# Two more prefetched weight slots, the residual summed during the routing, and the first expert's tokens taken by halves

### What is the reference?

```python
# 256 tokens, D = 1024, fp32 throughout
x = x + merged @ w_out                          # residual, kept transposed
h = rms_norm(x, norm_ffn)
p = softmax(h @ router)                         # 256 x 16
for e in range(16):                             # each expert takes its 32 best tokens
    g, idx = top_k(p[:, e], 32)
    t = h[idx]
    y = (silu(t @ w_gate[e]) * (t @ w_up[e])) @ w_down[e]
    x[idx] += g[:, None] * y
out = rms_norm(x, norm_final)
```

### What does the change do?

The experts' cycle of slots goes from twenty to twenty-two: a further place of the arena, and the residual's own tile once the residual has been added into PSUM. The two arena chunks of the tail are issued when the residual is final, the third when the normed tokens have been read, the fourth when the residual has been summed. The residual is now summed between the two routing transposes (with an identity followed by zeros as the first right side, which also clears the bank) and no longer behind experts 0 to 3; the separate zeroing matmuls go. The token transposes use three banks in place of four, so that banks 4 to 7 are free for the residual, and the last of the four groups of transposes comes behind the transposes of the affinities. The first product of each group of four experts waits for the gathered tokens by halves (four of eight 128-row pieces). Small tiles move: several into the rows where the last gain was; the gain now lands in a buffer of gathered tokens, and its load is issued at the thirteenth expert and not behind the first gather. The result is written to slot 0 in place of the residual's tile. Two semaphores are merged into others.

```diff
@@ -38,7 +38,7 @@
 SLOTS = 6
 TPC = 16
 AHEAD = 9
-BEHIND_BRANCH, BEHIND_W_OUT = 3, 2
+BEHIND_BRANCH, BEHIND_W_OUT = 3, 4
 EXTRA = AHEAD + BEHIND_BRANCH + BEHIND_W_OUT
 LEVELS = 6
 HALF = P // 2
@@ -226,16 +226,17 @@
 NORMED = {"scaled_ffn0": 8, "ffn0": 18, "gate0": 26, "scaled_kv": 27, "kv": 37, "mix1": 45, "keys": 53, "scaled_ffn1": 61, "ffn1": 71,
           "gate1": 79, "scaled_mix2": 80, "mix2": 90, "ffn2": 98, "out": 106}
-ZEROED = {"pad": 1, "stage": 3, "pool_in": 4, "scan": 6, "inverse": 8, "keys": 12, "pool": 14, "experts": 15}
+ZEROED = {"pad": 1, "stage": 3, "pool_in": 4, "scan": 6, "inverse": 8, "keys": 12, "pool": 14, "experts": 16}
 QK_V = {"sq": 0, "var": 5, "normed": 9, "rotated": 9, "roped": 15, "keys": 16}
 QK_PE = {"v": 0, "sum": 1, "rot": 4, "half": 9}
-QK_A = {"v": 1, "rsqrt": 2}
+QK_A = {"v": 1, "rsqrt": 2, "yb": 2}
+BOTH = {"weights": 1, "sum": 2}
 FIRST_A = {"tanh_c": 1, "ln_lambda": 2}
 FIRST_V = {"silu": 1, "decay_consts": 2}
 REL = {"sum": 1, "row": 2}
 LATE = {"consts": 32, "bias_out": 48, "final_gain": 64}
 LN_SUM = {"mean": 1, "var": 2, "bonus": 3, "g": 4}
-ROUTE_PE = {"sum": 2, "aff": 3, "place": 4}
+ROUTE_PE = {"sum": 2, "aff": 3, "residual": 4, "place": 5}
 ROUTE_V = {"bias": 1, "aff": 2, "place": 3, "select": 4}
...
@@ -331,7 +332,9 @@
         self.gain = sbuf("norm_gain", KD)
         self.silu_c = sbuf("silu_c", KD)
         rows = sbuf("silu_c_copies_modulation_rows_rstd", D)
-        self.silu32, self.mod_rows, self.rstd, self.final_gain = rows[:, 0:T], rows[:, T:3 * T], rows[:, 3 * T:4 * T], rows[:, :]
+        self.silu32, self.mod_rows, self.rstd = rows[:, 0:T], rows[:, T:3 * T], rows[:, 3 * T:4 * T]
+        self.act_, self.hid_e, self.hidT, self.ye = [rows[:, j * T:(j + 1) * T] for j in range(4)]
+        self.eye_zeros = rows[:, 0:4 * P]
         self.y_stat = sbuf("sums_of_the_last_norm", 5 * NT)
         self.rstd_x = sbuf("rstd_of_the_residual", T)
         n = (nc.sbuf_bytes_remaining // 4 - 64) if not callable(nc.sbuf_bytes_remaining) else nc.sbuf_bytes_remaining() // 4 - 64
@@ -407,12 +410,12 @@
             self.gates.append(area[:, keep + j * T:keep + (j + 1) * T])
         keep += (24 - N_EARLY) * T
         self.slots = [self.ring[:, j * n_slot:(j + 1) * n_slot] for j in range(SLOTS)]
-        at = [end - n_slot for end in ends[:-1]]
+        at = [end - n_slot for end in ends[:-2]]
         free = [x for x in at if x >= n or x + n_slot <= gate0 and x >= keep + (KD + 2) * T]
         last = [x for x in at if x < keep + KD * T]
         branch = [x for x in at if x not in free + last]
-        assert (len(free), len(branch), len(last)) == (AHEAD, BEHIND_BRANCH, BEHIND_W_OUT - 1), (free, branch, last)
-        self.slots += [whole[:, x:x + n_slot] for x in free + branch + last] + [self.hT_[:, :]]
+        assert (len(free), len(branch), len(last)) == (AHEAD, BEHIND_BRANCH, BEHIND_W_OUT - 2), (free, branch, last)
+        self.slots += [whole[:, x:x + n_slot] for x in free + branch + last] + [self.hT_[:, :], self.xT_[:, :]]
         self.experts_end = min(at)
         a = Arena(area, n, keep)
@@ -427,7 +430,7 @@
         self.pooled = tiles(a.take(4 * T), T)
         self.pbuf2, self.ptb2, self.stat2 = [[a.take(k) for _ in range(NBUF)] for k in (T, NT * P, 4)]
-        self.yg = self.xT_
+        self.yg = self.slots[0]
         a = Arena(area, n)
         self.htok_ = a.take(NT * D)
@@ -435,17 +438,15 @@
         self.htok = tiles(self.htok_, D)
         self.sel = a.take(NT * EXPERTS * CAP)
         self.xg = [a.take(KD * BATCH * CAP) for _ in range(2)]
+        self.final_gain = self.xg[0]
         self.sq8 = area[:, NT * D:NT * D + KD * T]
+        self.g4, self.comb = area[:, a.at:a.at + NT * P], area[:, a.at + NT * P:a.at + NT * P + T]
+        self.wk, self.mk, self.ps_ = [a.take(T)[0:EXPERTS, :] for _ in range(3)]
+        assert a.at <= self.experts_end
+
+        a = Arena(self.mod[:, :], 112)
         self.aff, self.post, self.st = a.take(NT * EXPERTS), a.take(NT * EXPERTS), a.take(6 * NT)
-        self.wk, self.mk, self.ps_ = [a.take(T)[0:EXPERTS, :] for _ in range(3)]
         self.m8 = a.take(8)[0:EXPERTS, :]
-        self.zeros = a.take(P)
-        assert a.at <= self.experts_end
-
-        a = Arena(area, n, a.at)
-        self.g4 = a.take(NT * P)
-        self.act_, self.hid_e, self.hidT, self.ye, self.comb = [a.take(T) for _ in range(5)]
-        assert a.at <= self.experts_end
     def col(self, name, j=0, n=1):
         a = COLS[name][0] + j
...
@@ -1236,23 +1237,41 @@
+    def token_flips(t):
+
+        for c in range(4):
+            ins = flip(B[t % 3][:, c * P:(c + 1) * P], hT[:, 4 * (t % 2) + c, t // 2 * P:(t // 2 + 1) * P])
+        ins.then_inc(s.h_flip, 1)
+
+    def residual_sum(j):
+
+        for a in range(NT):
+            for i in range(2):
+                tokens, at = m.xT[:, 2 * j + i, a * P:(a + 1) * P], a * T + i * P
+                if at == 0:
+                    ins = mm(B[4 + j][:, :], tokens, m.eye_zeros, True, False)
+                else:
+                    ins = mm(B[4 + j][:, at:at + P], tokens, ident, False, False)
+        return ins
+
     e.wait_ge(s.xT, 8 * NORM_FFN2 + KD)
+    for t in range(3):
+        token_flips(t)
+    e.wait_ge(s.root, NORM_FFN2 + 1)
+    e.wait_ge(s.zeroed, ZEROED["experts"])
+    residual_sum(0)
+    e.wait_ge(s.route_v, ROUTE_V["aff"])
     for j in range(NT):
-        for q in range(2):
-            for c in range(4):
-                ins = flip(B[2 * j + q][:, c * P:(c + 1) * P], hT[:, 4 * q + c, j * P:(j + 1) * P])
-            ins.then_inc(s.h_flip, 1)
-    e.wait_ge(s.route_v, ROUTE_V["aff"])
-    e.wait_ge(s.root, NORM_FFN2 + 1)
-    for j in range(NT):
-        ins = flip(B[4][0:EXPERTS, j * P:(j + 1) * P], m.aff[:, j * EXPERTS:(j + 1) * EXPERTS])
+        ins = flip(B[3][0:EXPERTS, j * P:(j + 1) * P], m.aff[:, j * EXPERTS:(j + 1) * EXPERTS])
     ins.then_inc(s.route_pe, 1)
-    e.wait_ge(s.zeroed, ZEROED["experts"])
+    e.wait_ge(s.h_tok, 1)
+    token_flips(3)
     for j in range(1, 4):
-        mm(B[4 + j][:, :], m.zeros, m.xT_[:, 0:512], True, False)
+        ins = residual_sum(j)
+    ins.then_inc(s.route_pe, 1)
     e.wait_ge(s.route_v, ROUTE_V["place"])
     for j in range(NT):
-        ins = flip(B[4][:, j * EXPERTS:(j + 1) * EXPERTS], m.ps_[:, j * P:(j + 1) * P])
+        ins = flip(B[3][:, j * EXPERTS:(j + 1) * EXPERTS], m.ps_[:, j * P:(j + 1) * P])
     ins.then_inc(s.route_pe, 1)
     def gather(g, k, out):
@@ -1265,29 +1284,32 @@
     e.wait_ge(s.route_v, ROUTE_V["select"])
     e.wait_ge(s.h_tok, 2 * NT)
     for half in range(2):
+        if half:
+            e.wait_ge(s.route_v, ROUTE_V["select"] + 1)
         for k in range(4):
             ins = gather(0, 4 * half + k, B[2 + half][:, k * P:(k + 1) * P])
         ins.then_inc(s.x_sum, 1)
-    def quarters(bank, name, lhs):
+    def quarters(bank, name, lhs, before_k=lambda k: None):
         for k in range(KD):
+            before_k(k)
             for j in range(4):
                 w = feed.tile(name, k, 2 * j, 2)
                 if (k, j) == (KD - 1, 3):
                     return mm(bank[32 * j:32 * j + 32, 0:QW], lhs(k), w, False, True)
                 fed(bank[32 * j:32 * j + 32, 0:QW], lhs(k), w, k == 0, k == KD - 1)
-    e.wait_ge(s.route_v, ROUTE_V["select"] + 1)
-    mm(B[4][:, :], m.zeros, m.xT_[:, 0:512], True, False)
     for x in range(EXPERTS):
         g, y = x // BATCH, x % BATCH
         xg = [m.xg[g % 2][:, k * P + y * CAP:k * P + (y + 1) * CAP] for k in range(KD)]
-        if y == 0:
-            e.wait_ge(s.x_out, 2 * g + 2)
         if x:
             e.wait_ge(s.e_act, x)
-        quarters(B[0], f"exp_gate{x}", lambda k: xg[k]).then_inc(s.e_gate, 1)
+
+        def tokens(k):
+            if y == 0 and k % 4 == 0:
+                e.wait_ge(s.x_out, 2 * g + k // 4 + 1)
+        quarters(B[0], f"exp_gate{x}", lambda k: xg[k], tokens).then_inc(s.e_gate, 1)
         e.wait_ge(s.g4, x + 1)
         if x:
             e.wait_ge(s.e_hidT, x)
@@ -1317,10 +1339,6 @@
             for k in range(4):
                 ins = gather(g + 1, 4 * (y - 1) + k, B[3][:, k * P:(k + 1) * P])
             ins.then_inc(s.x_sum, 1)
-        if x < 4:
-            for a in range(NT):
-                for i in range(2):
-                    mm(B[4 + x][:, a * T + i * P:a * T + (i + 1) * P], m.xT[:, 2 * x + i, a * P:(a + 1) * P], ident, False, False)
 def scalar_program(e, m, s, dram):
@@ -1669,7 +1687,7 @@
         act(m.sq8[:, n * T:(n + 1) * T], xT[:, n, :], ACT.Square).then_inc(s.square, 1)
         if n == 0:
             e.preload_act_table(ACT.Sqrt)
-    load(AHEAD + BEHIND_BRANCH + SLOTS)
+    load(AHEAD + BEHIND_BRANCH + SLOTS, AHEAD + BEHIND_BRANCH + SLOTS + 1)
     e.wait_ge(s.sumsq, NORM_FFN2)
     for j in range(NT):
         ins = act(m.st[:, j:j + 1], B[4 + j][:, 0:1], ACT.Sqrt, scale=1.0 / D, bias=m.col("eps"))
@@ -1682,8 +1700,10 @@
     for j in range(NT):
         for q in range(2):
```

(41 more changed lines are left out.)

### Where does the old version spend its time?

One profiled execution on the slowest core, in us unless ns is written; L12 is line 12 of the kernel. 1 busy time (PEld: TensorE's weight loads), 2 busy tenths in 40 slices (PEclk: granted clock), 3 DMA queues, 4 the chain that ended last, 5 costly groups with the idle time before them and its releaser, 6 DMA issues.

```text
span 1703.0 us, 25517 instructions
## 1 busy us (share of the span) xinstructions
PE 1497.7 (88%) x11156; PEld 1134.0 (67%) x11156; DVE 568.9 (33%) x1257; ACT 270.4 (16%) x662; POOL 66.9 (4%) x96
## 2 busy tenths in 40 slices
PE   7999999999999999999887899999987666666655
PEld 3687888888788888888665677887854232233222
DVE  2466544444245111146736633324220000000001
ACT  2142100001231000002323323221110000000001
POOL 0041000000000000000111012000000000000000
PEclk7999999999999999999999999999998877777786
DMA  9745687877335444443100001334979999999996
GB/s 394 302 149 222 272 315 278 340 289 265 137 103 226 169 157 160 150 148 132 43 26 26 26 27 50 125 123 149 395 295 420 421 420 420 419 420 419 420 420 259
DMA packets 57774, 405.92 MB, mean 238 GB/s; under 512 B 6200, under 2 KB 8504, under 8 KB 9152
## 3 DMA queue, kind: packets, MB, share of 16 engines
q1 hardware_dynamic: 53120, 384.06, 57.3%
q10 hardware_dynamic: 4544, 20.24, 3.0%
HBM read 403.21 MB, written 1.06 MB: 237 GB/s over the span
## 4 chain that ended last, share of the span: by engine, by line
PE 67%; DMA 25%; DVE 5%; ACT 1%; issue 0%; POOL 0%; SPq 0%; ACTq 0%; DVEq 0%; POOLq 0%
PE bank L504 66%; DMA arena<-weights 16%; DMA weight_ring<-weights 5%; DMA normed_T<-weights 4%; DVE arena L1733 3%; PE bank L511 1%; ACT arena L1331 1%; DVE arena L1739 1%; DVE arena L1736 1%; DVE ies_modulation_rows_rstd L2206 0%; DMA arena<-x 0%; POOL arena L2443 0%; ACT L1331 0%; DVE arena L2148 0%; DVE arena L2144 0%
## 5 line engine op out<-in xcount | busy, mean ns | idle before, releaser
L504 PE MATMUL bank<-normed_T,weight_ring 128*128 128x256 f32 x2528 | 579.1, 384 | 7.8 <-ACT arena L1331 5.7
L504 PEld LDWEIGHTS bank<-normed_T,weight_ring 128*128 128x128 f32 x2528 | 474.3, 191 | 85.5 <-ACT arena L1331 11.5
L504 PE MATMUL bank<-arena 64*64 64x64 f32 (+7 forms) x5350 | 415.1, 352 | 107.3 <-DMA arena<-weights 71.0
L504 PEld LDWEIGHTS bank<-arena 64*64 64x64 f32 (+5 forms) x5350 | 261.9, 147 | 260.0 <-DMA arena<-weights 108.2
L504 PE MATMUL bank<-arena,weight_ring 128*128 128x256 f32 (+1 forms) x1568 | 348.7, 381 | 3.2 <-DVE arena L1739 3.2
L504 PEld LDWEIGHTS bank<-arena,weight_ring 128*128 128x128 f32 x1568 | 296.7, 191 | 44.1 <-issue 3.6
L1331 ACT ACTIVATE arena<-bank 128x256 f32<-128x256 f32 (+3 forms) x320 | 116.3, 371 | 1054.3 <-PE bank L504 707.7
L1739 DVE SCALAR_TENSOR_TENSOR arena<-arena,bank 128x256 f32<-128x256 f32 x137 | 57.7, 421 | 499.0 <-PE bank L504 251.5
L504 PE MATMUL bank<-weight_ring,arena 128*32 128x256 f32 (+1 forms) x896 | 82.0, 455 | 33.7 <-DMA weight_ring<-weights 30.6
L504 PEld LDWEIGHTS bank<-weight_ring,arena 128*32 128x32 f32 (+1 forms) x896 | 33.0, 126 | 76.1 <-DMA weight_ring<-weights 41.3
L1739 DVE SCALAR_TENSOR_TENSOR arena<-weight_ring,silu_c,arena 128x1024 f32<-128x1024 f32 x63 | 80.8, 1283 | 2.1 <-DVE arena L1739 0.4
(11 more groups left out here) (131 smaller groups left out, 529.2 us busy)
## 6 DMA issues: line engine op xcount, KB each, us to landing
weight_ring<-weights SPq DMA_DIRECT2D x240, 1024.0 KB, 6.3
arena<-weights SPq DMA_DIRECT2D x116, 1024.0 KB, 27.4
arena<-weights ACTq DMA_DIRECT2D x13, 1024.0 KB, 23.8
normed_T<-weights SPq DMA_DIRECT2D x8, 1024.0 KB, 29.1
arena<-packed ACTq DMA_DIRECT2D x1, 2720.0 KB
arena<-bias_by_distance ACTq DMA_DIRECT2D x2, 1024.0 KB, 15.8
arena<-x SPq DMA_DIRECT2D x1, 1024.0 KB, 5.0
normed_T<-weights ACTq DMA_DIRECT2D x1, 1024.0 KB, 4.8
```

The lines of the kernel that those rows point to most:

```text
L504: return e.matmul(out, lhsT, rhs, start=start, stop=stop, skip_group_check=True)
```

### How fast was the old version?

| | |
|---|---|
| time, median of 3 executions | 1704.87 us (1701.92 to 1706.51) |
| time of the profiled execution | 1704.78 us |
| its span | 1703.0 us |
| mean granted TensorE clock | 0.932 |
| TensorE matmul, weight load busy | 1497.7 us (88%), 1134.0 us (67%) |
| VectorE, ScalarE, GpSimd busy | 568.9, 270.4, 66.9 us |
| DMA packets | 405.92 MB, mean 238 GB/s |
| DMA in the last twelve of 40 slices (42.6 us each) | 395 295 420 421 420 420 419 420 419 420 420 259 GB/s |

### What was predicted before the run?

The prediction took the kernel to be bound by the weight stream (DMA engines full at 420 GB/s); terms -5.0, -1.5, -0.8, +0.4 and +1.3 summed to -5.6 us, giving 1699.3 us, range 1696.5 to 1703.5.

### Faster or slower?

The edit hardly moved the run time (-0.44%).

The changed kernel takes 1696.59 us, median of 6 executions (1692.63 to 1697.34), against 1703.39 us for the kernel before beside it (1701.37 to 1706.79). The ratio is 0.9956 with a 95% interval of 0.9945 to 0.9967, so 7.5 us less (5.6 to 9.4) on 1704.87 us. Faster, and by more than the forecast -5.6 us, which is just the near end of that interval. The profiled execution was the fastest of the six (1692.63 us, span 1690.8 us), so its 12.2 us against the span before are more than the change is worth.

The account below looks back on a forecast made before the run.

Parts of the forecast that it names:

- Two more chunks fetched while the DMA engines idle: Ahead of the first freed slot's refill: two more chunks fetched in the idle stretch, -5.0 us if issued by about 1242.
- TensorE stays at full clock in the gather: In the gather: with the residual in TensorE's idle time ahead, full clock and 3.9 us instead of 5.47, -1.5 us.
- The first product no longer waits for the second half of the tokens: At the first gate product: no 0.8 us wait for the second half's copy and the zeroing, -0.8 us.
- The residual may delay the placing: Between the routing transposes: about 4.9 us of residual matmuls in a hole about that long may delay the placing, +0.4 us.
- The last gain's load leaves the idle stretch for the full stream: The 0.5 MB load, issued in the idle stretch at 1246.88 before, now falls into the full stream, +1.3 us.
- The change takes 4.6 us of TensorE work out of the experts' loop: Behind experts 0 to 3: the matmuls taken out there were off the path; no term in the sum.
- The other way that was feared: At the last chunk: waiting for the furthest-behind DMA engine, plus placing delayed some us, ends near 1708 us; slower: chance 0.05.

### Why the forecast had the direction and the mechanism, but too small a gain

**The main cause.** The kernel's end is set by the stream of expert weights, which runs at 420 GB/s from the first slot that an expert frees to the last chunk. The change has two chunks of 1 MB fewer to fetch behind that moment, and the moment comes 2.5 us earlier, counted from the end of the norm ahead of the routing (1.6 us by TensorE's clock in the gather, 0.8 us by a wait that went). With the slots put back to twenty, the stretch from the first refill to the last chunk was 440.3 us, with twenty-two 435.3 us: 5.0 us for two chunks, 2.5 us each. Two more kernels with twenty slots had 440.3 and 440.4 us, one more with twenty-two 435.3. The time rose from 1696.6 to 1699.2 us by medians, by the ratios 3.2 us with an uncertainty of about 2.6, which holds the 5.0.

**Step by step.** The prediction summed five terms to -5.6 us; measured was -7.5 us (5.6 to 9.4 less).

- *Two more chunks fetched while the DMA engines idle, -5.0 us.* Right: -5.0 in the traces.
- *TensorE stays at full clock in the gather, since the residual's sums fill its idle time, -1.5 us.* Right. With the residual put back behind the experts, in the kernel with the slots back at twenty, the granted clock fell to 0.51, the lower level of 1.2 GHz, after TensorE had been idle for 2.36 us, and the first refill came 1.6 us later. The Trainium skill, "TensorE: Matmul & The Clock Gate", section "What's actually happening", says that the throttled state is the default and that activity releases it. The trace agrees: 1.00 with the residual's matmuls ahead of the gather, 0.50 to 0.63 without them. The size is that of an execution: the gather took 3.84 us at full clock, 5.47 in the kernel before, and 6.29 in another with the same idle time.
- *The first product no longer waits for the second half of the tokens, -0.8 us.* Right: -0.76 in the trace, with only that wait put back.
- *The residual may delay the placing (the second pair of small transposes, ahead of the gather), +0.4 us.* Didn't happen: the residual's matmuls end at 1238.1, the transposes start at 1238.49. From GpSimd's memset, which follows the last normed tokens, to VectorE's scan are 8.68 us before and after, and to the gather's start 10.73.
- *The last gain's load leaves the idle stretch for the full stream, +1.3 us.* This is the step that failed. It took the DMA engines at the load's old place for idle because they were idle when it was issued. But a 0.5 MB load issued 1.39 us ahead of the first refill is still moving when the refill comes. With only this load moved in the kernel before, the earliest refill landed 4.8 us after its issue and not 6.8, and the stretch from that refill's issue to the last chunk was 440.4 us and not 441.1, with the load's bytes now inside it. The term is -0.7 us and not +1.3: +0.1 by the bytes on either side, and the rest from the end of the stream, where the 16 DMA engines ran out more evenly (2.4 MB in the last 10 us and not 2.0). This is read from traces; the time of that kernel, ratio 0.9997 (0.9986 to 1.0008), would allow +1.3 as well. The Trainium skill, "DMA: Bandwidth & Descriptors", section "Issuing engines are not separate DMA queues", has loads started by different engines run on the same 16 DMA engines and interleave. The trace agrees: this load is ScalarE's, and SyncE's refill landed 2.0 us later for it.

With the measured terms the sum is -5.0 - 1.6 - 0.8 + 0.0 - 0.7 = -8.1 us, where the ratio gives -7.5 (5.6 to 9.4 less). Of the 2.5 us between this sum and the forecast the gain's load makes 2.0.

**What wasn't the cause.** The change takes 4.6 us of TensorE work out of the experts' loop. Put back there, it left the stretch from first refill to last chunk at 440.3 us, the same as without it: TensorE waits for chunks in that loop anyway, 111 us in all in the kernel before. The prediction had that right. Nor are the 12.2 us between the two profiled spans (1703.0 and 1690.8 us) the change's worth: 2.0 us of them arose ahead of all that was changed, and 1.9 us are the TensorE clock in the very last product and mix (1.94 and 2.12 us against 1.07 and 1.17).

The other way that was feared, a time near 1708 us because the last chunk waits for the DMA engine furthest behind, didn't come: two chunks less were 5.0 us less, though the load of the gain ran amid the stream. The last chunk does wait for engines that are behind, as they run out over some 8 us (DMA share 0.82, 0.53, 0.45, 0.12 in the last four windows of 2 us with the load moved, 0.58, 0.49, 0.39, 0.04 without); but it was the load's old place that made this worse, and not the new one.

### What carries over to other kernels?

When a stream of loads sets the end, count first when the first slot comes free, and how many chunks are left then. Here a slot that could be filled in a hole of the stream was worth one chunk's time, 2.5 us, and 4.6 us of work taken from the engine that waits for the stream were worth nothing. A hole in the DMA engines' work ends where the next stream's bytes begin, not where the side load is issued: issue it early in the hole (not tried here), or count it in full at either place. Look at the stream's end too: of the 2.0 us that the gain's load was misjudged by, about half lay there, in DMA engines that ran out unevenly. Work that has to be done anyway can keep TensorE's clock up if it is put into TensorE's idle time ahead of a chain that TensorE is on.

### What did the runs show of the hardware?

- TensorE's clock fell after a short wait. In the kernel before TensorE is idle from 1237.69 us (the zeroing matmuls' start at 1234.95 plus their 2.74) to 1240.49, 2.8 us, and the windows from 1242 on have it at 0.53 and 0.62; the copy behind the gather's first sixteen passes starts 3.18 us after the gather does, where it is 2.09 us in the changed kernel. The kernel with only the gain's load moved, of the same code up to there and idle for 2.80 us as well, had the clock at 0.50 and took 6.29 us for the gather and not 5.47: what such a fall costs differs from one execution to the next.
- A load of 0.5 MB issued 1.39 us ahead of a 1 MB load delayed its landing by 2.0 us, more than the 1.25 us that its bytes take at 420 GB/s; in the windows around it the engines moved 311 and 328 GB/s, where they moved 418 and 414 without it. Why the rate dips there stays open.
- The 16 DMA engines end a long stream of 1 MB loads unevenly: over the last 10 us ahead of the last chunk they move 2.4 MB, where 420 GB/s would be 4.2, and 2.0 MB in the kernel with a 0.5 MB load just ahead of the stream.
- The clock in the last product and mix doesn't follow the code, and is worth 1.9 us at the end: the profiles of the kernel before and of the one with twenty slots and the residual put back show the lower level, the other four the full one, among them one with the old code of the tail. What decides it wasn't tried.
